# Last attention head: order of totals, additions and output chunks

### Which function is being tuned?

```python
def reference(x, ...):
    h = x
    for i in range(2):
        y = rms_norm(h, mix_norm[i])
        h = h + (gmlp_mixer(y, ...) if i == 0 else moba_mixer(y, b_w_qkv, b_w_o))
        h = h + conv_ffn(rms_norm(h, ffn_norm[i]), ...)     # norm 3 of the kernel: i == 1
    return rms_norm(h, final_norm)

def moba_mixer(h, w_qkv, w_o):      # 8 heads of 128, 2048 positions, rotary q and k
    # each query sees its own block of 256 (causal) and the 3 past blocks
    # whose mean key scores highest
    p = softmax([scores of chosen blocks, scores of own block])
    out = p @ v
    return out @ w_o                # 1024 x 1024

def rms_norm(x, g):
    return x * rsqrt(mean(x * x) + EPS) * g
```

### What does the change do?

In head 7, the totals of norm 3's tiles 0 and 1 are no longer taken in the two rotating banks but in the first 256 columns of both banks of a score pair, ahead of the scores of steps 11 and 19 (which use only the other columns); each square is multiplied in two halves of 256 columns. VectorE adds the chunks of a step before it masks the next step. Chunks 6 and 7 of tile 2 move behind the last weighted values, ahead of the last turn. Tile 3's eight chunks use o_bank's two banks and one of a_bank, and the totals of tile 2 come behind tile 3's second chunk.

```diff
@@ -174,9 +174,9 @@
 
 
 
-OUT_IN_LAST = {4: (0, 0, 2), 5: (0, 2, 4), 6: (0, 4, 6), 7: (0, 6, 7), 8: (0, 7, 8),
+OUT_IN_LAST = {4: (0, 0, 2), 5: (0, 2, 4), 6: (0, 4, 6), 7: (0, 6, 8),
                9: (1, 0, 2), 10: (1, 2, 4), 11: (1, 4, 5), 12: (1, 5, 6), 13: (1, 6, 7), 14: (1, 7, 8),
-               15: (2, 0, 2), 16: (2, 2, 4), 17: (2, 4, 6), 18: (2, 6, 7), 19: (2, 7, 8)}
+               15: (2, 0, 2), 16: (2, 2, 4), 17: (2, 4, 5), 18: (2, 5, 6)}
 
 
 def extras_in(h, i):
@@ -187,18 +187,17 @@
     if h == 7 and i in OUT_IN_LAST:
         tt, a, b = OUT_IN_LAST[i]
         x += [("wo", 1, tt, dc) for dc in range(a, b)]
-    if h == 7 and i in (9, 15):
-        x.append(("stat", 0 if i == 9 else 1))
     return x
 
 
 def beside_scores(h, i):
+
 
 
     if i == 1:
         return [("flip", h, 0), ("flip", h, 1)]
     if h == 7:
-        return []
+        return {11: [("stat", 0, None)], 19: [("stat", 1, None)]}.get(i, [])
     if i == 5:
         return ([("out", h - 1, 3, 1)] if h not in (0, 4) else []) + [("out", h, 0, 0)]
     return {11: [("out", h, 1, 0)], 18: [("gate", h + 1, 1)], 19: [("out", h, 2, 1)]}.get(i, [])
@@ -215,7 +214,12 @@
     if h == 3:
         return [("wo", 0, tt, dc) for tt in range(3) for dc in range(8)] + [("out", 3, 3)] + [("wo", 0, 3, dc) for dc in range(8)]
     last = [("wo", 1, 3, dc) for dc in range(8)]
-    return [("out", 7, 3)] + last + [("stat", 2), ("stat", 3)]
+    return [("wo", 1, 2, 6), ("wo", 1, 2, 7), ("out", 7, 3)] + last[:2] + [("stat", 2)] + last[2:] + [("stat", 3)]
+
+
+def in_output_bank(x):
+
+    return x[:3] == ("wo", 1, 3) and x[3] % 3 < 2
 
 
 def bank_users():
@@ -229,6 +233,8 @@
     bank, before, last = {}, {}, {}
     b = 1
     for user in order:
+        if in_output_bank(user):
+            continue
         b = OTHER_UNITS.index(user[2]) % 2 if user[0] == "unit" and user[1] else 1 - b
         bank[user], before[user], last[b] = b, last.get(b), user
     return bank, before
@@ -557,6 +563,16 @@
     def bank_of(*user):
         return a_bank[BANK[user]]
 
+    def wo_bank(hg, tt, dc):
+        return o_bank[dc % 3] if in_output_bank(("wo", hg, tt, dc)) else bank_of("wo", hg, tt, dc)
+
+    def stat_place(g, tt):
+
+        if g == 3 and tt < 2:
+            return pair[HALF_OF["stat", tt][0] % 2][:, :, 0:256]
+        bank = bank_of("stat", tt)[:, :] if g == 3 else pb[STAT[g][tt % 2]]
+        return bank.rearrange("p (a c) -> p a c", a=1)
+
     def beside(key, cols):
 
         g, half = HALF_OF[key]
@@ -578,10 +594,12 @@
 
     def pe_sums(e, g, tt, cs):
 
-        bank = bank_of("stat", tt)[:, :] if g == 3 else pb[STAT[g][tt % 2]]
+        place = stat_place(g, tt)
+        parts = 2 if g == 3 and tt < 2 else 1
         for c in cs:
             if c == 0 and g == 3:
-                pe_take(e, "stat", tt)
+                if parts == 1:
+                    pe_take(e, "stat", tt)
             elif c == 0 and tt >= 2:
                 e.wait_ge(rs_ln.sem, rs_ln.at[g, tt - 2])
             if act_squares(g, tt, c):
@@ -590,8 +608,11 @@
                 e.wait_ge(sq_dve.sem, sq_dve.at[g, tt, c])
             if (g, tt, c) == (0, 0, 0):
                 e.wait_ge(setup.sem, setup.at["ones"])
-            e.matmul(bank, lhsT=ones[:, :], rhs=(sqb3 if g == 3 else sqb)[:, SQ_SLOT[g, tt, c], :], start=c == 0,
-                     stop=c == 7).then_inc(stat_mm.sem, 1)
+            square = (sqb3 if g == 3 else sqb)[:, SQ_SLOT[g, tt, c], :]
+            n = 512 // parts
+            for a in range(parts):
+                mm = e.matmul(place[:, a, :], lhsT=ones[:, :], rhs=square[:, a * n:(a + 1) * n], start=c == 0, stop=c == 7)
+            mm.then_inc(stat_mm.sem, 1)
 
     def pe_wait_y(e, g, tt, c):
         e.wait_ge(y_dve.sem, y_dve.at[g, tt, c])
@@ -705,6 +726,8 @@
                             e.wait_ge(evac.sem, evac.at[l, G, n - 4, "t" + w])
                         elif G == 1:
                             e.wait_ge(dn_add.sem, dn_add.at[l, 0, 6 + bank // 4, bank % 4])
+                        elif l == 1 and n == 2:
+                            e.wait_ge(wb_add.sem, wb_add.at[1, 3, 7])
                         elif l == 0 and bank < 6:
                             e.wait_ge(wo_add.sem, wo_add.at[(1, *WO_ORDER[1][(12, 13, 14, 15, 10, 11)[bank]])])
                         for k in CHUNKS:
@@ -825,9 +848,14 @@
             e.wait_ge(landed, value)
         if dc == 0:
             e.wait_ge(at_ok.sem, at_ok.at[hg * 4 + 3, tt])
-        pe_take(e, "wo", hg, tt, dc)
+        if not in_output_bank(("wo", hg, tt, dc)):
+            pe_take(e, "wo", hg, tt, dc)
+        elif dc < 3:
+            e.wait_ge(an_ok.sem, an_ok.at[7, 3, dc])
+        else:
+            e.wait_ge(wb_add.sem, wb_add.at[hg, tt, dc - 3])
         for k in range(4):
-            mm = e.matmul(bank_of("wo", hg, tt, dc)[:, :], lhsT=wo[:, k, :], rhs=attnT[:, k, ts(tt)], start=k == 0, stop=k == 3)
+            mm = e.matmul(wo_bank(hg, tt, dc)[:, :], lhsT=wo[:, k, :], rhs=attnT[:, k, ts(tt)], start=k == 0, stop=k == 3)
         mm.then_inc(wb_mm.sem, 1)
 
     def pe_extra(e, what, *at):
@@ -851,6 +879,8 @@
                     e.wait_ge(at_ok.sem, at_ok.at[x[1], x[2]])
                 elif x[0] == "gate":
                     e.wait_ge(gate_out.sem, gate_out.at[x[1]])
+                elif x[0] == "stat":
+                    e.wait_ge(rs_ln.sem, rs_ln.at[3, x[1]])
                 else:
                     e.wait_ge(mrow_ok.sem, mrow_ok.at[x[1], x[2]])
         for x in beside_scores(h, i):
@@ -858,6 +888,8 @@
                 pe_turn_out(e, *x[1:])
             elif x[0] == "gate":
                 pe_gate(e, *x[1:])
+            elif x[0] == "stat":
+                pe_sums(e, 3, x[1], CHUNKS)
             else:
                 pe_flip_mask(e, *x[1:])
         for j in range(2):
@@ -936,8 +968,8 @@
             main = [k for k in NT if k[0] != 3]
             done = (g, tt - 2) if g == 3 else main[main.index((g, tt)) - 2]
             e.wait_ge(y_dve.sem, y_dve.at[(*done, 7)])
-        bank = bank_of("stat", tt)[:, :] if g == 3 else pb[STAT[g][tt % 2]]
-        e.activation(out=rs_of(g, tt), in_=bank, func=AF.Ln, scale=1.0 / D, bias=epst[:, :]).then_inc(rs_ln.sem, 1)
+        place = stat_place(g, tt)
+        e.activation(out=rs_of(g, tt).rearrange("p (a c) -> p a c", a=2 if g == 3 and tt < 2 else 1), in_=place, func=AF.Ln, scale=1.0 / D, bias=epst[:, :]).then_inc(rs_ln.sem, 1)
         e.wait_ge(rs_ln.sem, rs_ln.at[g, tt])
         e.activation(out=rs_of(g, tt), in_=rs_of(g, tt), func=AF.Exp, scale=-0.5).then_inc(rs_ok.sem, 1)
 
@@ -1065,6 +1097,8 @@
                 act_turned(e, x[1], x[2])
             elif x[0] == "gate":
                 act_gate_out(e, x[1])
+            elif x[0] == "stat":
+                act_rsqrt(e, 3, x[1])
             else:
                 e.wait_ge(flip_mm.sem, flip_mm.at[h, x[2]])
                 if h > 0:
@@ -1104,15 +1138,17 @@
                 for extra in extras_in(h, i):
                     if extra[0] == "out":
                         act_turned(e, *extra[1:])
-                if h == 7 and i in (10, 16):
-                    act_rsqrt(e, 3, 0 if i == 10 else 1)
             if h == 7:
                 act_squares_of(e, extras_in(7, NS - 1))
             for extra in extras_behind(h):
                 if extra[0] == "out":
                     act_turned(e, *extra[1:])
-                act_squares_of(e, [extra])
-        act_rsqrt(e, 3, 2)
+
+                    act_squares_of(e, extras_behind(h)[:2] if h == 7 else [])
+                elif extra == ("stat", 2):
+                    act_rsqrt(e, 3, 2)
+                elif extra[:3] != ("wo", 1, 2):
+                    act_squares_of(e, [extra])
         act_rsqrt(e, 3, 3)
 
 
@@ -1354,7 +1390,7 @@
         e.wait_ge(wb_mm.sem, wb_mm.at[hg, tt, dc])
         if hg == 1:
             e.wait_ge(wb_add.sem, wb_add.at[0, tt, dc])
-        e.tensor_tensor(out=hT[:, dc, ts(tt)], in0=bank_of("wo", hg, tt, dc)[:, :], in1=hT[:, dc, ts(tt)], op=ALU.add).then_inc(wb_add.sem, 1)
+        e.tensor_tensor(out=hT[:, dc, ts(tt)], in0=wo_bank(hg, tt, dc)[:, :], in1=hT[:, dc, ts(tt)], op=ALU.add).then_inc(wb_add.sem, 1)
 
     def dve_extra(e, what, *at):
         if what == "wo":
@@ -1374,6 +1410,9 @@
                 done = bank_done_before(h, i)
                 if done and done[2] == 0:
                     dve_normalize(e, *done)
+
+                for extra in extras_in(h, i):
+                    dve_extra(e, *extra)
                 after = step_ahead(h, i, 1)
                 if after:
                     done = bank_done_before(*after)
@@ -1387,8 +1426,6 @@
                 for c in chunks_in(h, i):
                     if c % 2 == 1:
                         dve_unit(e, h + 1, units_of(h + 1)[c // 2])
-                for extra in extras_in(h, i):
-                    dve_extra(e, *extra)
                 if h == 7 and 12 <= i:
                     dve_y(e, 3, 0, (i - 12,))
```

### What did one profiled run look like?

How to read it: one execution, slowest core, us unless ns; L and a number is a source line. 1 busy time by engine, 2 the same in 40 slices (tenths; PEclk the granted TensorE clock), 3 DMA queues, 4 the chain that set the end, 5 groups by cost and what they waited for, 6 DMA issues and landing times.

```text
span 1775.4 us, 30207 instructions; the slowest of 8 cores (1769.9 to 1775.4 us)
## 1 busy us (share of the span) xinstructions
PE 1684.4 (95%) x9632; PEld 828.7 (47%) x9632; DVE 1257.8 (71%) x2048; ACT 996.4 (56%) x1719; POOL 181.5 (10%) x233
## 2 busy tenths in 40 slices
PE   5999999999999999999889999998799999999996
PEld 1454445444444444444456654664344444444442
DVE  4366526529996289973888887886689972699836
ACT  3752284228883078852366652665479850588723
POOL 0011101100000000000232221231000000000000
PEclk9999999999999999999999999999899999999998
DMA  8545544722212322242023242333022223222305
GB/s 216 108 60 85 101 88 60 115 52 36 37 29 33 52 36 43 35 98 35 1 57 59 57 68 43 52 58 58 1 48 36 33 34 49 39 45 33 48 10 190
DMA packets 45545, 103.99 MB, mean 59 GB/s; under 512 B 3728, under 2 KB 16016, under 8 KB 44752
## 3 DMA queue, kind: packets, MB, share of 16 engines
q0 software_dynamic: 23040, 68.17, 24.0%
q1 hardware_dynamic: 22352, 33.90, 7.1%
HBM read 159.59 MB, written 10.62 MB: 96 GB/s over the span
## 4 chain that ended last, share of the span: by engine, by line
PE 84%; DVE 7%; issue 4%; ACT 3%; DMA 2%; DVEq 0%; ACTq 0%; SPq 0%
PE pb L713 17%; PE pair L713 17%; PE pair L733 10%; PE pb L733 7%; PE pair L640 6%; PE pair L675 4%; PE pb L789 4%; PE pair L626 4%; PE pb L830 2%; PE pb L626 2%; PE pair L866 2%; PE pb L890 2%; PE pb L593 2%; PE pb L675 2%; DVE yT L1178 1%
## 5 line engine op out<-in xcount | busy, mean ns | idle before, releaser
L713 PE MATMUL pb<-yT,wslot 128*128 128x512 bf16 x1408 | 311.7, 379 | 1.0 <-DVE yT L1178 0.9
L713 PE MATMUL pair<-yT,wslot 128*128 128x512 bf16 x1408 | 311.4, 379 | 0.0
L1246 DVE SCALAR_TENSOR_TENSOR tu<-au,cst,tu 128x512 f32<-128x512 f32 x352 | 263.0, 747 | 16.4 <-ACT tu L1008 4.2
L1246 DVE SCALAR_TENSOR_TENSOR tg<-ag,cst,tg 128x512 f32<-128x512 f32 x352 | 262.3, 745 | 5.3 <-ACT tg L1008 4.9
L1053 ACT ACTIVATE pT<-pair 128x1024 bf16<-128x1024 f32 (+1 forms) x160 | 149.0, 937 | 128.8 <-PE pair L866 128.1
L713 PEld LDWEIGHTS pb<-yT,wslot 128*128 128x128 bf16 x1408 | 137.7, 98 | 167.9 <-issue 2.4
L713 PEld LDWEIGHTS pair<-yT,wslot 128*128 128x128 bf16 x1408 | 137.8, 98 | 166.0
L1419 POOL DMA_DIRECT2D wslot<-wts x148 | 83.3, 564 | 1251.6 <-PE pb L713 621.8
L924 ACT ACTIVATE sqb<-hT 128x512 bf16<-128x512 f32 x132 | 77.4, 622 | 216.0 <-DVE hT L1254 86.6
L1003 ACT ACTIVATE ag<-pair 128x512 f32<-128x512 f32 x88 | 52.7, 599 | 149.7 <-PE pair L713 149.3
L789 PE MATMUL pb<-yT,wslot 128*128 128x512 bf16 x512 | 126.4, 379 | 10.5 <-DVE r L1291 9.3
(11 more groups left out here) (137 smaller groups left out, 2386.3 us busy)
## 6 DMA issues: line engine op xcount, KB each, us to landing
wslot<-wts POOLq DMA_DIRECT2D x84, 512.0 KB, 5.4
wslot<-wts POOLq DMA_DIRECT2D x40, 256.0 KB, 3.8
wslot<-wts POOLq DMA_DIRECT2D x24, 352.0 KB, 4.3
hT<-xT SPq DMA_DIRECT2D x8, 1024.0 KB, 9.9
mrep<-maskrows SPq DMA_DIRECT2D x16, 384.0 KB, 8.9
outT<-hT SPq DMA_DIRECT2D x3, 2048.0 KB, 6.9
mrep<-maskrows SPq DMA_DIRECT2D x8, 512.0 KB, 6.1
wxd<-wts POOLq DMA_DIRECT2D x8, 352.0 KB, 8.7
```

Source lines behind the costliest of these rows:

```text
L713: mm = e.matmul(pb[bank], lhsT=wu[:, k, b, :], rhs=yT[:, k, ts(tt)], start=k == 0, stop=k == 7)
L1246: e.scalar_tensor_tensor(out=t[:, i, :], in0=a[:, lo:lo + 512], scalar=cw(l, chunk, k), in1=t[:, i, :], op0=ALU.mult, op1=ALU.add).then_in ...
```

### What were the times without the change?

| | |
|---|---|
| time, median of 3 runs | 1778.75 us (1778.25 to 1779.29) |
| profiled execution, its own time | 1776.96 us |
| its span, slowest of 8 cores | 1775.4 us (cores 1769.9 to 1775.4) |
| granted TensorE clock, mean of each core | 0.987 to 0.991 |
| busy: TensorE / VectorE / ScalarE | 95% / 71% / 56% |
| chain that ended last | TensorE 84%, VectorE 7%, issue 4%, ScalarE 3%, DMA 2% |

### What happened to the run time?

Change in run time: -0.89%.

| | before | after |
|---|---|---|
| time, median | 1778.75 us | 1762.4 us |
| ratio of the times | 1 | 0.9911, interval 0.9899 to 0.9923 |
| span of the profiled execution, slowest core | 1775.4 us | 1760.9 us |
| median span of a die's four cores | 1772.1 us | 1757.3 us |

The kernel is faster by 0.89%, 15.8 us by the ratio; 16.35 us lie between the two medians.

What follows compares the result with a forecast made beforehand. The last attention head was taken as bound by hand-overs, not by one engine. Terms of about 14.5 us, less 3 us for new waits, led from 1778.75 us to 1767 us, 8 in 10 between 1761.5 and 1773.5 us.

Steps and rivals of the forecast that it cites:

- The term for the totals: Last head: both 2.07 us waits for norm 3's logarithm go, 4 us, less about 0.5 us for late squares.
- The clock's term: TensorE in the last head: fewer gaps should give back some clock, 2 us.
- The additions ahead of the masks: Last head, mask copy: chunks 4 and 5 run during it, weighted values follow the mask directly; about 4 us less.
- The two chunks behind the last weighted values: Before the last turn: the 2.85 us wait is mostly covered by two moved output chunks; 2 us.
- Three banks and earlier totals of tile 2: Tail: last chunks stop waiting for VectorE, 2 us; earlier scalings free TensorE of about 1 us in the feed-forward's first columns.
- The deduction of 3 us for new hand-over waits: Last head: VectorE, ScalarE and TensorE each have close to 30 us of work, so new waits take 3 us back.
- The strongest counter-case: Last head: some 19 additions of 0.69 us each delay weighted values; 13 us come back, 1782.5 us; slower given 0.03.

### Why was the prediction right, and where its sum was short?

The forecast was 1767 us, a gain of 11.75 us, with 1761.5 to 1773.5 us as the range. The kernel took 1762.4 us, 15.8 us less by the ratio, within the range and near its low end. Direction and mechanism were right: TensorE waited for hand-overs, and the change took most of these waits away. Two terms of the sum were too small and a deduction was too large.

**The main cause** is where norm 3's totals of tiles 0 and 1 are taken. Moved beside the scores, with nothing else of the change but one chunk of tile 0 a step earlier, which this needs, they made the kernel 8.0 us faster (ratio 0.9955, interval 0.9942 to 0.9969). Moved back into the changed kernel's two rotating banks, they took 6.9 of its 15.8 us away.

**The term for the totals was mis-sized.** The prediction counted only the two waits of 2.07 us in which an output chunk stood behind the logarithm that reads the totals, less 0.5 us for late squares: 3.5 us. It measured 8.0 us. Those two waits did go: 4.1 us before, none after. But the totals, 1.9 us of matmuls each, also moved to places where TensorE had waited for something else. With the totals alone moved, the waits for the turned head outputs were 1.5 us instead of 2.4 us, and those for additions ahead of a total's last square 0.3 us instead of 1.1 us; with the totals alone put back into the changed kernel, they were 3.3 us instead of 1.9 us and 0.7 us instead of none. With less idle time the clock rose too. Over the stretch from the mask's transposes to the last totals, on the slowest cores, moving the totals alone cut TensorE's idle time from 16.8 to 11.7 us, and its busy time from 63.7 to 60.6 us for the same products.

**The clock's term was mis-sized: 2 us forecast, about 4.5 us by the traces.** In the changed kernel the same products kept TensorE busy for 57.3 us instead of 63.7 us on the slowest core. Of these 6.3 us some 4.5 are the clock, by an estimate from the granted clock of the two stretches (0.92 of 80.5 us, 0.97 of 64.5 us): about 9 us fewer at 1.2 GHz. Eight output matmuls that took 3.47 us before take 1.89 us now. That idle time itself lowers this clock was shown with the kernel before: with nothing changed except 40 matmuls in its waits, whose results are thrown away, it gained 5.5 us (ratio 0.9969, interval 0.9960 to 0.9979), and its granted clock was 1.00 where it had been 0.72 to 0.88. Those 5.5 us hold for the slowest core, which sets the time; on the median core the stretch became 2.4 us shorter. The Trainium skill, "TensorE: Matmul & The Clock Gate", section "A second HAM failure mode: psum-queue depth-cycling", tells of a kernel that cycles through banks and in which short idles between groups of matmuls make the clock swing between half and full rate. The fillers agree: with the idle time filled, the clock stayed at full rate. The clock's gain isn't a fifth part of the change to add to the others; each of them brings its share, so the parts can't be summed with it.

**The additions ahead of the masks** were forecast at 4 us: chunks 4 and 5 should run while the mask rows are still being copied. They did, and the 3.3 us in which they had stood still went. Undone alone, the order of VectorE brought a wait of 3.21 us and eight matmuls at half rate (3.41 us) back. It cost 1.8 us by the ratios, whose intervals overlap, and 3.8 us of the stretch on the traces' median core. The step held; its size is known only to be 2 to 4 us.

**The two chunks behind the last weighted values** (2 us forecast) cut the wait ahead of the last turn from 2.85 to 1.19 us. Undone alone they cost 1.3 us in the median core and 1.8 us by the ratio, not separable from nothing in time.

**Three banks and earlier totals of tile 2** (2 us plus 1 us in the feed-forward's first columns) agree with the forecast: undone together they cost 3.0 us by the ratio, with intervals that just overlap, and 2.1 us of the stretch on the median core. Waits of 0.24 us for each of the last chunks and three waits of 0.29 us for scalings were back in the trace.

**The deduction of 3 us for new hand-over waits was too large.** It was argued from close to 30 us of work on each engine; over the stretch it is 45.6 us for VectorE, 41.4 us for ScalarE and 63.7 us for TensorE, of 80.5 us. New waits exist: the weighted values wait 2.5 us for masks, against 0.5 us before. But waits of the same kind went elsewhere, for turned outputs (2.4 to 1.9 us) and for additions ahead of a total (1.1 us to none), in part those counted with the totals above, so about 0.4 us net was lost. In all, TensorE's idle time in the stretch fell from 16.8 to 7.2 us.

**The strongest counter-case** was that additions queued ahead of masks would delay the weighted values at every step and cost 13 us, 1782.5 us in all. Waits for masks grew by 2.0 us in all. VectorE did not bound the stretch as a whole: it was busy for 46.8 of 64.5 us even after the change.

The four parts undone one by one lose 1.8, 6.9, 1.8 and 3.0 us, 13.5 of 15.8 us. Each of these is known to about 3 us only, so nothing more can be read from the rest.

### What carries over to other kernels?

Where TensorE waits in several short places, price each wait twice: its own length, and the matmuls behind it where their rows show half rate (not every wait had such rows behind it). Work that has to be done somewhere, such as totals or a chunk of an earlier tile, was best put here where TensorE already waited for another engine; look for its new neighbours' waits as well as the one that it leaves. Filling the waits with useless matmuls is a cheap experiment that prices the clock without taking a wait away.

### What did the runs show of the hardware?

The cores differed in this stretch although they run the same program. Before, it took from 74.8 to 81.1 us, and the slowest core sets the time; after, 62.8 to 65.3 us; with fillers alone, 74.0 to 75.1 us. The weighted values behind the mask copy began 16.5 to 20.2 us after the transposes before, and 17.3 to 18.4 us with fillers. Most of the spread came with the clock: before, the core with 74.8 us had a mean granted clock of 0.98 in the stretch and the core with 81.1 us one of 0.89; with fillers all eight had 1.00, and these two cores took 74.8 and 75.0 us. How much the copy adds is open, since no run varied the copy alone. From before to after, the longest stretch became 15.8 us shorter and the median 12.7 us.

Splitting each total's matmul into two of 256 columns cost nothing that shows: 16 took 1.91 us, where 8 of 512 columns take 1.89 us. In the kernel before, four output matmuls took 1.61 us behind one wait of 2.07 us and 1.02 us behind another of the same length, so a wait's length in one trace didn't tell what the clock would do behind it.
